# Softmax division moved into the transposes of the probabilities, and gate work of VectorE moved within an attention step

### Which function is being tuned?

```python
for blk in range(S // Q_BLOCK):                 # 8 blocks of 128 queries
    q0 = blk * Q_BLOCK
    L = q0 + Q_BLOCK
    s = einsum('bhqd,bhkd->bhqk', q[:, :, q0:L], k[:, :, :L]) * scale
    s = s + F[:, :, q0:L, None] - F[:, :, None, :L]
    s = where(kpos[None, :] <= qpos[:, None], s, -inf)
    p = softmax(s, axis=-1)
    outs.append(einsum('bhqk,bhkd->bhqd', p, v[:, :, :L]))
```

### What was edited?

The probabilities are no longer scaled. Instead VectorE multiplies the identity by the reciprocal of each row's sum (a 128 x 128 tile, `turn_diag`, two of them, in unused space) and TensorE multiplies each block of the probabilities by that tile, which turns it and scales it at once. VectorE's extra work moves from the end of a step to between `row_max` and the reciprocal, and partly to other steps: `round_lo` to steps 2, 7 and 12, the product with `kk`'s factor to step 10, the scans to steps 11, 13 and 14 (three, three, two), the subtraction to step 15, the last product to step 16. ScalarE's Exp of `kd_cols` goes from step 14 to 15. In pending rounds `mix_hgrn_out` is in the same place of step 1.

```diff
+        turn_diag = [ov("turn_diag0", [P, P], F32, 82.25), ov("turn_diag1", [P, P], F32, 83.25)]
...
                 for kb in range(j + 1):
-                    last = pe.transpose(ps[:, 1, kb // 4, (kb % 4) * P:(kb % 4 + 1) * P],
-                                        probs[:, n % 2, kb * P:(kb + 1) * P], ident[:, :])
+                    last = pe.matmul(ps[:, 1, kb // 4, (kb % 4) * P:(kb % 4 + 1) * P],
+                                     probs[:, n % 2, kb * P:(kb + 1) * P], turn_diag[n % 2][:, :], start=True, stop=True)
...
-                    if n == 14:
+                    if n == 15:
                         act.wait_ge(g_kd0, i + 1)
                         act.activation(kd_cols[:, :], kd_cols[:, :], ACT.Exp).then_inc(g_e, 1)
...
-            def scale_probs(i, n):
-                L = (n % TT + 1) * P
+            def scaled_diagonal(i, n):
+
                 dve.wait_ge(t_exp, 2 * TT * i + n + 1)
                 dve.reciprocal(row_inv[:, n % 2:n % 2 + 1], row_sum[:, n % 2:n % 2 + 1]).then_inc(t_inv, 1)
                 dve.wait_ge(t_inv, 2 * TT * i + n + 1)
-                dve.tensor_scalar(probs[:, n % 2, 0:L], probs[:, n % 2, 0:L], row_inv[:, n % 2:n % 2 + 1], None,
-                                  ALU.mult).then_inc(t_P, 1)
+                if n >= 2:
+                    dve.wait_ge(t_T, 2 * TT * i + n - 1)
+                dve.tensor_scalar(turn_diag[n % 2][:, :], ident[:, :], row_inv[:, n % 2:n % 2 + 1], None, ALU.mult
+                                  ).then_inc(t_P, 1)
...
+            def gate_step(i, n):
+
+
+                if n == 9:
+                    dve.wait_ge(g_sig, 4 * i + 1)
+                    dve.tensor_scalar(f_cols[:, :], f_cols[:, :], one_less_lb[:, bass.ds(i, 1)],
+                                      lb[:, bass.ds(i, 1)], ALU.mult, ALU.add).then_inc(g_gates, 1)
+                if n == 10:
+                    dve.wait_ge(g_sig, 4 * i + 2)
+                    dve.tensor_scalar(kk[:, :], kk[:, :], one_less_lb[:, bass.ds(i, 1)], None, ALU.mult
+                                      ).then_inc(g_gates, 1)
+                if n in (11, 13, 14):
+                    dve.wait_ge(g_ln, i + 1)
+                    for t in {11: (0, 1, 2), 13: (3, 4, 5), 14: (6, 7)}[n]:
+                        ts = slice(t * P, (t + 1) * P)
+                        last = dve.tensor_tensor_scan(z_b[:, ts], ones[:, :], f_cols[:, ts], 0.0, ALU.mult, ALU.add)
+                    if n == 14:
+                        last.then_inc(g_b, 1)
+                if n == 15:
+                    dve.wait_ge(g_b, i + 1)
+                    bv = z_b[:, :].rearrange("p (t r) -> p t r", r=P)
+                    dve.tensor_tensor(kd_cols[:, :].rearrange("p (t r) -> p t r", r=P),
+                                      bv[:, :, P - 1:P].broadcast_to([P, TT, P]), bv, ALU.subtract).then_inc(g_kd0, 1)
+
             def attention(i, pending):
                 for n in range(2 * TT + 2):
                     if n < 2 * TT:
                         row_max(i, n)
-                    if n < 2 * TT:
-                        scale_probs(i, n)
+                        if n == 1 and pending:
+                            mix_hgrn_out(i)
+                        if n in (2, 7, 12):
+                            round_lo(i, {2: 1, 7: 2, 12: 3}[n])
+                        gate_step(i, n)
+                        scaled_diagonal(i, n)
...
-                    if n == 15:
+                    if n == 16:
                         dve.wait_ge(g_e, 3 * i + 1)
                         dve.tensor_tensor(kd_cols[:, :], kd_cols[:, :], kk[:, :], ALU.mult).then_inc(g_kdT, 1)
```

More of the change, by code:

```diff
@@ L2011, in attention @@
                         rms_inverse(hgrn_rms, i)
-                    if n == 1 and pending:
-                        mix_hgrn_out(i)
                     if n >= 3 and n % 2 == 1:
                         out_group(i, (n - 3) // 2)
[L2016 to L2042, removed]
-                    if n == 15:
+                    if n == 16:
                         dve.wait_ge(g_e, 3 * i + 1)
```

### What did one profiled run look like?

How to read it: one execution, slowest core, us unless ns; L and a number is a source line. 1 busy time by engine, 2 the same in 40 slices (tenths; PEclk the granted TensorE clock), 3 DMA queues, 4 the chain that set the end, 5 groups by cost and what they waited for, 6 DMA issues and landing times.

```text
span 2183.9 us, 27992 instructions
## 1 busy us (share of the span) xinstructions
PE 2082.5 (95%) x10081; PEld 1738.9 (80%) x10081; DVE 1361.0 (62%) x1903; ACT 848.6 (39%) x1219; POOL 123.3 (6%) x211
## 2 busy tenths in 40 slices
PE   4999999999999978998998998899999999999998
PEld 4888888887888867887877877787888888888787
DVE  6987777755563646566565566837866666633433
ACT  5433333322342455455455455524433333322322
POOL 5000000002100000000000000000000000000000
PEclk7999999999999989989999999899999999999999
DMA  9254445338644310100100110143223222254453
GB/s 366 88 137 137 124 133 144 96 138 301 234 154 144 116 35 20 31 20 20 32 20 20 31 29 20 61 120 109 68 86 86 86 77 75 79 212 144 147 166 121
DMA packets 181918, 230.88 MB, mean 106 GB/s; under 512 B 7508, under 2 KB 137676, under 8 KB 180812
## 3 DMA queue, kind: packets, MB, share of 16 engines
q1 hardware_dynamic: 155300, 132.72, 20.3%
q0 software_dynamic: 23424, 84.16, 11.7%
q10 hardware_dynamic: 3112, 12.86, 1.6%
HBM read 189.59 MB, written 40.11 MB: 105 GB/s over the span
## 4 chain that ended last, share of the span: by engine, by line
PE 81%; DVE 7%; ACT 5%; DMA 3%; issue 3%; SPq 0%; POOL 0%; ACTq 0%; DVEq 0%
PE ps L725 25%; PE ps L726 24%; PE ps L727 24%; PE ps L988 2%; DMA ada_late<-in_w_ada_dram 1%; PE ps L936 1%; DVE neg_max L1978 1%; PE ps L740 1%; DMA ada_second<-in_w_ada_dram 1%; ACT probs L1403 1%; PE ps L733 1%; PE ps L922 1%; DMA x_rows<-in_x_dram 1%; PE ps L925 0%; ACT L1403 0%
## 5 line engine op out<-in xcount | busy, mean ns | idle before, releaser
L725 PE MATMUL ps<-h_hi,w_hi 128*128 128x512 f32 x720 | 293.7, 408 | 12.0 <-DVE h_lo L1736 4.9
L727 PE MATMUL ps<-h_hi,w_lo 128*128 128x512 f32 x720 | 286.8, 398 | 0.0
L726 PE MATMUL ps<-h_lo,w_hi 128*128 128x512 f32 x720 | 286.5, 398 | 0.0
L725 PE MATMUL ps<-da_hi,dw_hi 128*128 128x512 f32 x704 | 277.0, 393 | 3.9 <-DVE dw_lo L1840 3.9
L727 PE MATMUL ps<-da_hi,dw_lo 128*128 128x512 f32 x704 | 275.2, 391 | 0.0
L726 PE MATMUL ps<-da_lo,dw_hi 128*128 128x512 f32 x704 | 275.2, 391 | 0.0
L725 PE MATMUL ps<-T_hi,op_hi 128*128 128x512 f32 x640 | 249.4, 390 | 0.0
L727 PE MATMUL ps<-T_hi,op_lo 128*128 128x512 f32 x640 | 249.0, 389 | 0.0
L726 PE MATMUL ps<-T_lo,op_hi 128*128 128x512 f32 x640 | 249.0, 389 | 0.0
L1210 ACT ACTIVATE op_hi<-S_f 128x512 fp32r<-128x512 f32 x160 | 100.8, 632 | 309.6 <-PE ps L727 299.4
L1837 DVE TENSOR_TENSOR da_lo<-act_raw,da_hi 128x512 fp32r<-128x512 f32 x88 | 60.9, 692 | 213.3 <-ACT da_hi L1259 213.2
(11 more groups left out here) (289 smaller groups left out, 3606.4 us busy)
## 6 DMA issues: line engine op xcount, KB each, us to landing
w_raw<-in_ffn_w_out_dram POOLq DMA_DIRECT2D x84, 512.0 KB, 3.7
raw<-in_ffn_w_in_dram SPq DMA_DIRECT2D x44, 512.0 KB, 5.4
raw_odd<-in_ffn_w_in_dram SPq DMA_DIRECT2D x44, 512.0 KB, 5.7
act_rows<-act_out SPq DMA_DIRECT2D x44, 512.0 KB, 3.5
act_raw<-act_rows SPq DMA_DIRECT2D x88, 256.0 KB, 2.6
ada_ring<-in_w_ada_dram POOLq DMA_DIRECT2D x32, 512.0 KB, 3.8
raw<-in_w_in_mix_dram SPq DMA_DIRECT2D x29, 512.0 KB, 3.9
ada_late<-in_w_ada_dram POOLq DMA_DIRECT2D x24, 512.0 KB, 4.7
```

The costliest lines, as they stand in the source:

```text
L725: pe.matmul(dst, whi, mhi, start=start, stop=False)
L726: pe.matmul(dst, whi, mlo, start=False, stop=False)
L727: return pe.matmul(dst, wlo, mhi, start=False, stop=stop)
```

### How long did it take before?

| | |
|---|---|
| time, median of 3 executions (lowest, highest) | 2190.21 us (2189.12, 2190.42) |
| time of the profiled execution | 2185.66 us |
| its span, first to last instruction | 2183.9 us |
| granted TensorE clock, mean over the span | 0.978 |
| TensorE / VectorE / ScalarE busy | 2082.5 / 1361.0 / 848.6 us |
| four rounds of the mixer, about | 804 to 1380 us of the span |

### What happened to the run time?

New time over old: 1.0033, so close to no change.

Fourteen executions of each kernel: 2195.11 us after (2191.16 to 2198.43) against 2188.88 before (2179.65 to 2195.69). The ratio is 1.0033 with a 95% interval from 1.0021 to 1.0045, so the change makes the kernel 0.2 to 0.45% slower, 6.2 us between the medians. Forecast were 0.29% and 6.4 us. In us the interval reaches from 4.6 to 9.9, so a match to 0.2 us is finer than this measurement can show and is in part luck.

A forecast was written before the change was run, and what follows sets the result against it. TensorE, busy 95% of the span, was taken as the bound; per round 7.9 us of products less 6.4 us of removed stalls gave +6.4 us in all, a median of 2196.6 us, 0.29% slower, range 2187 to 2205.

The forecast's parts named there:

- Part 1: TensorE's transposes become products: one record, 0.11 us, more for each of 288 blocks, 32.3 us in all.
- Part 2: VectorE scales a 128-wide tile instead of L columns, beside other work: costed at nothing.
- Part 3: VectorE's and ScalarE's moved work fits idle time before the reciprocal; stalls before the next scores shrink, 34.2 to about 9 us.
- step 14: Mixer round: the subtraction ahead of the maximum goes, so 5.55 us becomes 4.42 like step 6, -1.13.
- The sum: Four mixer rounds: 7.9 us added and 6.4 taken back a round, +1.48 each, +6.4 us in all, 0.29% slower.
- steps 7 and 8: Mixer round: 15 blocks add 1.65 us, 0.10 of stall goes, +1.55; together 11.1 us instead of 9.5.
- step 6: Mixer round: maximum stays behind `pT_lo_tile` and `out_group`, so it keeps 4.42 us; products fill 0.66 of 0.75 stall.
- Step 11: Mixer round: ScalarE's Ln and two table loads set it; `pT_hi` starts later, 4.83 to 5.28 us, +0.45.
- The stalls did not stay: Rival: something other than moved work holds up the maximum; 2222 us with all staying, 2210 with half; chance 0.11.
- all go: Rival: all attention stalls vanish, ScalarE's two and that of step 6 included; 2187.5 us; chance 0.08.
- Cheap products: Rival: a product costs no more than a transpose, so only Part 3 acts; -17 us, 2173; chance 0.06.
- four records: Rival: each block takes four records, 0.22 us more per block than summed; about 2260 us; chance 0.03.

The follow-up runs named there:

- moves alone: Changed kernel with transposes and scaling of all L probabilities as before, only VectorE's and ScalarE's work moved: 0.9930 of the kernel before, 2172.09 us.
- products alone: Kernel before with products against the scaled identity, no work moved: 1.0046 of the kernel before, 1.0067 when run again.

### Why was the prediction right?

*Part 1, 0.11 us a block.* Confirmed three times: 288 records more, 31.9 us more busy time, and 10.8 us forecast against 11.6 (7.0 to 14.4 by the interval) where nothing hides the products. With the gaps gone, the products cost 313.2 - 289.0 = 24.2 us of attention; with the old order 325.0 - 305.5 = 19.5.

The rule that the Trainium skill gives for FP32 ("TensorE: Matmul & The Clock Gate", Terms, transpose mode 4x faster) is not what this kernel shows: a product has two records of 0.112 us where a transpose has one, so the ratio is two.

*Part 2 at nothing.* Confirmed within 0.2 us a round. VectorE's 15 us less work bought nothing, as it had not been late with it.

*Part 3, the stalls that go.* Confirmed by step: every forecast length but that of step 14 is within 0.12 us of the measured one, and moves alone give 305.5 - 289.0 = 16.5 us (16 forecast). The two halves do not simply add up: products alone are +19.5, moves alone -16.5, together +7.7 instead of +3.0. In the old order gaps took in 32.3 - 19.5 = 12.8 us of the extra records. With the moves, fewer gaps are left; they take in 32.3 - 24.2 = 8.1, mostly in steps 6, 11 and 14, which are as long with the products as without; the 4.7 us between are paid again.

*The sum.* +6.4 us forecast, +7.7 in the profiles' attention, +6.2 between the medians. The sum missed 1.3 us. In the second round it lies in three places: step 14 (4.68 instead of 4.42), the end (0.12) and steps 7 and 8 (0.09). Step 14 was set equal to step 6. It isn't, as VectorE's timeline of the changed kernel shows, first in step 6, then in step 14:

```profile
988.24 0.82 DVE L1996 TENSOR_TENSOR pT_lo<-ps,pT_hi 128x640 fp32r<-128x640 f32 x1 [2.50 <-ACT pT_hi L1412]
988.98 0.41 DVE L2003 COPY mixed<-ps 64x256 f32 x1
989.31 1.07 DVE L1979 TENSOR_REDUCE neg_max<-ps 128x1 f32<-128x896 f32 x1
...
1027.85 0.83 DVE L1996 TENSOR_TENSOR pT_lo<-ps,pT_hi 128x640 fp32r<-128x640 f32 x1 [2.49 <-ACT pT_hi L1412]
1028.71 0.43 DVE L2003 COPY mixed<-ps 64x256 f32 x1
1029.17 1.09 DVE L1979 TENSOR_REDUCE neg_max<-ps 128x1 f32<-128x896 f32 x1
```

The copy starts 0.74 us after `pT_lo` in one and 0.86 in the other, the maximum 0.33 and 0.46 after the copy: 0.25 us in all, and with the copy out of that place both steps have 4.36 us. So the mechanism was right and this term was mis-sized by 0.26 us a round. The kernel with `out_group` out of the way (the changed one with that move, first step 6, then step 14) has the maximum at the same distance behind `pT_lo` in both:

```profile
985.91 0.82 DVE L1996 TENSOR_TENSOR pT_lo<-ps,pT_hi 128x640 fp32r<-128x640 f32 x1 [2.49 <-ACT pT_hi L1412]
986.66 1.08 DVE L1979 TENSOR_REDUCE neg_max<-ps 128x1 f32<-128x896 f32 x1
...
1025.46 0.82 DVE L1996 TENSOR_TENSOR pT_lo<-ps,pT_hi 128x640 fp32r<-128x640 f32 x1 [2.49 <-ACT pT_hi L1412]
1026.20 1.08 DVE L1979 TENSOR_REDUCE neg_max<-ps 128x1 f32<-128x896 f32 x1
```

The forecast was read off the second round, and two things in other rounds were not in it. The first round met its own forecast (+1.99 us for +1.97) only by chance: its step 1 ran at a mean granted clock of 0.78 before and of 1.00 after, 0.38 us shorter, and that hid the misses of its later steps. In the fourth round step 1 had a stall before, which the prediction put at none. There `round_lo` at the end of step 0 held up the maximum, and with its move to step 2 the stall went, so this round became 1.76 us longer, the second and third 1.97 and 1.98:

```profile
1280.06 1.23 DVE L1970 TENSOR_TENSOR w_lo<-raw,w_hi 128x1024 fp32r<-128x1024 f32 x1 [2.07 <-ACT w_hi L1390]
1281.20 0.42 DVE L1978 TENSOR_REDUCE neg_max<-ps 128x1 f32<-128x256 f32 x1
...
1282.27 0.44 PE L922 MATMUL ps<-k_st,q_st 128*128 128x384 f32 x1 [0.18 <-ACT probs L1403]
```

*Step 11.* The forecast of +0.45, from ScalarE's chain alone, was met exactly. ScalarE's timeline in the changed kernel shows 4.16 us from `pT_hi` to the exponential, where the earlier trace rows have 4.15, only started 0.28 us into the step (1012.32) instead of ahead of it:

```profile
1012.60 0.38 ACT L1412 ACTIVATE pT_hi<-ps 128x256 fp32r<-128x256 f32 x1 [1.15 <-PE ps L937]
1013.00 1.28 ACT L1449 ACT_TABLE_LOAD   x1
1014.30 1.15 ACT L1449 ACTIVATE f_cols<-f_cols,ln_floor 128x1024 f32<-128x1024 f32 x1
1015.47 1.28 ACT L1404 ACT_TABLE_LOAD   x1
1016.76 0.69 ACT L1404 ACTIVATE probs<-ps,neg_max 128x512 f32<-128x512 f32 x1
```

*The rivals.* The stalls did not stay (34.2 to 8.8 us). They did not all go either: steps 9 and 11 kept theirs. Cheap products and four records are refuted for plain f32 operands.

*Outside attention.* The profiled spans differ by 12.8 us, 5 more than attention explains. Of these, 4.3 us arise before the first round, where both kernels have the same instructions; it starts in the kernel before and in the changed one at

```profile
804.92 0.30 PE L922 MATMUL ps<-k_st,q_st 128*128 128x128 f32 x1 [2.84 <-issue]
```

```profile
809.20 0.30 PE L923 MATMUL ps<-k_st,q_st 128*128 128x128 f32 x1 [2.68 <-issue]
```

The mean granted clock of the changed kernel's profile was 0.975 against 0.978; by the same estimate as above that is some 7 us. This looks like the scatter of executions and not like the change: the kernel before had 0.973 to 0.982 in its 28 executions above, and in the fourteen executions of the changed kernel, four had 0.978 and took 2191.2 to 2192.8 us, four had 0.974 or 0.975 and took 2195.3 to 2198.4.

### What carries over to other kernels?

Read an in-order kernel step by step, with the gap of each step and the operation just ahead of the late one: the forecast of a sum of +0.3% came from ten step lengths, of which the averages show none. Work that moves off an engine that is not late buys nothing, while the same work put on the engine that bounds is paid wherever its gaps are already closed; test the two halves of a change apart, since here one alone was worth -0.7% and hid behind the other. Before multiplying by an identity instead of transposing, look at how many records such a product of these types has in the trace.

### What did the runs show of the hardware that was not expected?

- A 128 x 128 product of plain f32 operands is two records on TensorE, of fp32r operands one, at the pace of a transpose (0.116 against 0.112 us), although the group's row calls both types f32.
- VectorE begins an instruction while the one before still runs: in step 6 the copy starts 0.08 us before `pT_lo` ends, and the maximum 0.08 before the copy ends. Around the copies of the second head, which write partitions 64 to 127, it does not: they start 0.03 us after. Without the copy between them, the maximum starts 0.75 and 0.74 us after `pT_lo` in the two heads. Why was not tried.
- The kernel with the products alone kept a mean granted clock near 0.980 in twelve executions, the kernel before one near 0.977; by the estimate above this is worth 6.6 us, as much as the whole change.
